# Two expert tiles held for the first gather of layer 1, token places by row tile, extra tiles at pairs 5 and 10, finer waits in the attention

## What was changed

In layer 1 the last two tiles that fit into the slots ahead of the first gather, (1, 1, 0) and (1, 1, 1), are issued only once the first gather has landed; before, only the second of them was held, and until the gather was issued. The places are computed for row tiles 0 to 2 and then for tile 3, with the rank of tile 3 and the totals in banks of their own, and the table product takes the two parts one after the other; it now stands ahead of the second key quarter, with the totals behind it. In layer 0 the last row tile's layer norm is finished ahead of its router choice, in layer 1 behind it, as before. The extra key tile moves from pair 3 to pair 5, the extra value tile from pair 8 to pair 10. The scores of the first two heads wait for their own keys and queries alone, one output product moves behind the last transposes, and the first output projection takes the high parts of the attention's output one by one.

```diff
@@ -59,14 +59,15 @@
 SPATIAL_AT = 2
 MIXED_ORDER = (4, 5, 6, 7, 0, 1, 2, 3)
 
-O_BEFORE = {6: (0, 1), 7: (2, 3)}
+O_BEFORE = {6: (0, 1), 7: (2,)}
+O_AFTER = range(3, KD)
 
 WO_ORDER = ((0, 0), (1, 0), (0, 1), (1, 1), (2, 0), (2, 1), (3, 0), (3, 1))
 ROUTE_FIRST, ROUTE_AT = (0, 1), (3, 0)
 ROUTE_NEXT, ROUTE_NEXT_AT = 2, (3, 1)
 LAST = TT - 1
 
-LOOP_TILES = {3: "k", 8: "v"}
+LOOP_TILES = {5: "k", 10: "v"}
 LOOP_TILE = {"k": 1, "v": 0}
 V_SLOT, ROUTER_PAIR = 2, 5
 ROUTER_PARTS = GROUPS + 1
...
@@ -74,7 +75,7 @@
 MID_FILLS = (3, 2)
 END = PAIRS - 1
 END_BANKS = (BC0, BC1, BX, BHA, BHB, BT, BY0, BC0)
-HELD_TILE = (1, 1, 1)
+HELD_TILES = ((1, 1, 0), (1, 1, 1))
 
 def schedule():
 
...
@@ -218,7 +219,7 @@
             for n in O_BEFORE.get(j, ()):
                 job("o", l, n)
             job("pt", l, j)
-        for n in range(4, 8):
+        for n in O_AFTER:
             job("o", l, n)
         job("ln_cols", l)
         proj_rows(l, "wo")
...
@@ -230,11 +231,15 @@
         xt_jobs(3 * l + 2, [LAST])
         job("route", l, LAST)
         job("rank", l)
+        job("last", l)
         quarter(0)
+        job("table", l)
+        job("total", l)
         quarter(1)
-        job("table", l)
         quarter(2)
         quarter(3)
+        if l == 0:
+            turn[0] += BANKS - 2
         for p in range(PAIRS):
             moe_tiles(l, p, range(PAIR_TILES))
         moe_jobs(l)
...
@@ -729,8 +733,8 @@
                     slot, _, free = tile_slots[name]
                     wait_free(free)
                     p, j = name[2:]
-                    if (l, p, j) == HELD_TILE:
-                        sp.wait_ge(gather_begun, l + 1)
+                    if (l, p, j) in HELD_TILES:
+                        sp.wait_ge(*main[l].gathered_by(0))
                     load = load_columns if p == END and j >= 4 else load_halves if p in HALVED else load_moe
                     load(l, moe_view(slot), j, 2 * p, 2 * p + 1, landed[slot])
                 else:
...
@@ -770,16 +774,16 @@
 
             known = set()
 
-            def split_product(dst, tile, x_known, operands, w_low_last=False, as_they_come=False):
+            def split_product(dst, tile, x_known, operands, w_low_last=False, as_they_come=None):
 
                 number = split_number(*tile)
                 passes = ((0, 0), (1, 0), (0, 1)) if w_low_last else ((0, 0), (0, 1), (1, 0))
                 for n, (x_low, w_low) in enumerate(passes):
                     if n == 0 or x_low:
                         x_known(x_low)
-                    for i, k in enumerate(MIXED_ORDER if as_they_come and n == 0 else range(KD)):
+                    for i, k in enumerate(MIXED_ORDER if as_they_come == ("mix", 0) and n == 0 else range(KD)):
                         if as_they_come and n == 0:
-                            pe.wait_ge(hi_set, highs_done["mix", 0] - KD + i + 1)
+                            pe.wait_ge(hi_set, highs_done[as_they_come] - KD + i + 1)
                         if k % split_chunks == 0 and not x_low and (number, w_low, k) not in known:
 
                             known.add((number, w_low, k))
...
@@ -897,7 +901,7 @@
                     if what == "mix" and l == 0 and (t, c) == MEMT_AT:
                         transpose_mem()
                     rows((what, l, t, c), (what, l, c), parts_, t, lambda low: x_known(low, t, c),
-                         as_they_come=(what, l, t, c) == ("mix", 0, *ROWS_ORDER[0]))
+                         as_they_come={("mix", 0, 0, 0): ("mix", 0), ("wo", l, 0, 0): ("o", l)}.get((what, l, t, c)))
 
             def split_keys(c):
                 turn = split_number("k", 0, c) % 2
...
@@ -1020,11 +1024,13 @@
                         continue
                     for m in range(4):
                         columns(("q", l, c, m), ("q", l, c), m, xt_known(site))
-                for c in range(2):
+                def heads_known(c):
                     for j in range(4 if (l, c) == (1, 0) else 2):
                         wait_drained(pe, "k", l, c, j)
                     for m in range(4):
                         wait_drained(pe, "q", l, c, m)
+
+                heads_known(0)
                 scores(l, 0)
                 scores(l, 1)
                 def outputs(ns):
...
@@ -1040,6 +1046,8 @@
                         mm.then_inc(done, 1)
 
                 for j in range(8):
+                    if j + 2 == TT:
+                        heads_known(1)
                     if j + 2 < 8:
                         scores(l, j + 2)
                     if j in O_BEFORE and O_BEFORE[j][0] == 0:
...
@@ -1049,14 +1057,12 @@
                     outputs(O_BEFORE.get(j, ()))
                     pe.wait_ge(p_ready, 8 * l + j + 1)
                     transposes(("pt", l, j), [work[:, j % 2, q * P:(q + 1) * P] for q in range(4)])
-                outputs(range(4, 8))
+                outputs(O_AFTER)
 
                 def mixed(low, t, c):
                     if (t, c) != ROWS_ORDER[0]:
                         return
-                    if not low:
-                        pe.wait_ge(hi_set, highs_done["o", l])
-                    else:
+                    if low:
                         for n in range(8):
                             wait_drained(pe, "o", l, n)
                 pe.wait_ge(ln_rows_landed, 32 * (l + 1))
...
@@ -1083,25 +1089,31 @@
 
             def rank(l):
 
+                one = lambda t: chosen[:, t * EXPERTS:(t + 1) * EXPERTS]
+                pe.wait_ge(chosen_ready, TT * l + LAST)
                 dst, done = begin("rank", l)
-                pe.wait_ge(chosen_ready, TT * l + 3)
-                one = lambda t: chosen[:, t * EXPERTS:(t + 1) * EXPERTS]
                 pe.matmul(dst[:, 0:3 * EXPERTS], before[:, :], chosen[:, 0:3 * EXPERTS], start=True, stop=False)
                 pe.matmul(dst[:, EXPERTS:3 * EXPERTS], ones[:, :], chosen[:, 0:2 * EXPERTS], start=False, stop=False)
-                pe.matmul(dst[:, 2 * EXPERTS:3 * EXPERTS], ones[:, :], one(0), start=False, stop=False)
-                last, total = (dst[:, n * EXPERTS:(n + 1) * EXPERTS] for n in (3, 4))
-                for t in range(3):
-                    for whole in (last, total):
-                        pe.matmul(whole, ones[:, :], one(t), start=False, stop=False)
+                pe.matmul(dst[:, 2 * EXPERTS:3 * EXPERTS], ones[:, :], one(0), start=False, stop=True).then_inc(done, 1)
+                last, known_last = begin("last", l)
+                for t in range(LAST):
+                    pe.matmul(last[:, 0:EXPERTS], ones[:, :], one(t), start=(t == 0), stop=False)
+
                 def late():
-                    pe.wait_ge(chosen_ready, TT * l + 4)
-                    pe.matmul(last, before[:, :], one(3), start=False, stop=False)
-                    pe.matmul(total, ones[:, :], one(3), start=False, stop=True).then_inc(done, 1)
+                    pe.wait_ge(chosen_ready, TT * l + TT)
+                    pe.matmul(last[:, 0:EXPERTS], before[:, :], one(LAST), start=False, stop=True).then_inc(known_last, 1)
                 return late
 
-            def by_block(dst, slots, values):
-
-                for n in range(2 * TT):
+            def total(l):
+                dst, done = begin("total", l)
+                for t in range(TT):
+                    mm = pe.matmul(dst[:, 0:EXPERTS], ones[:, :], chosen[:, t * EXPERTS:(t + 1) * EXPERTS],
+                                   start=(t == 0), stop=(t == LAST))
+                mm.then_inc(done, 1)
+
+            def by_block(dst, slots, values, ns=range(2 * TT)):
+
+                for n in ns:
                     t, c = n // 2, n % 2
                     for h in range(2):
                         mm = pe.matmul(dst[h * SLOTS:(h + 1) * SLOTS, :], slots[:, t, c, :], values(t, c, h),
...
@@ -1110,9 +1122,11 @@
 
             def slot_table(l):
 
-                pe.wait_ge(place_ready, l + 1)
                 dst, done = begin("table", l)
-                by_block(dst[:, 0:PAIRS], at_slot, lambda t, c, h: at_num[:, t, c, h:EXPERTS:2]).then_inc(done, 1)
+                for part, ns in enumerate((range(2 * LAST), range(2 * LAST, 2 * TT))):
+                    pe.wait_ge(place_ready, 2 * l + part + 1)
+                    mm = by_block(dst[:, 0:PAIRS], at_slot, lambda t, c, h: at_num[:, t, c, h:EXPERTS:2], ns)
+                mm.then_inc(done, 1)
 
             def gate_table(l):
 
...
@@ -1310,8 +1324,9 @@
                 rank_late = rank(l)
                 quarter(0)
                 rank_late()
+                slot_table(l)
+                total(l)
                 quarter(1)
-                slot_table(l)
                 quarter(2)
                 quarter(3)
                 experts(l)
...
@@ -1459,7 +1474,7 @@
                           bank("pt", l, j).rearrange("p (h m s) -> p h m s", h=2, m=MT))
                     if j + 2 < 8:
                         exps(j + 2)
-                high_outputs(range(4, 8))
+                high_outputs(O_AFTER)
```

(47 more changed lines are left out.)

## What the kernel has to compute

```python
ALPHA = (2.0 * DEPTH) ** 0.25          # DEPTH 2, SEQ 512, D_MODEL 1024, float32
def reference(x, mem, ...):
    for l in range(DEPTH):             # even layer: pooling + spatial gating; odd: gated short convolution
        ...
        x = layer_norm(ALPHA * x + mix, ln_g[l, 0], ln_b[l, 0])
        xa = memory_cross_attn(x, mem, wq_x[l], wk_x[l], wv_x[l], wo_x[l])
        x = layer_norm(ALPHA * x + xa, ln_g[l, 1], ln_b[l, 1])
        ff = hierarchical_moe(x, wr_group[l], br_group[l], wr_expert[l], br_expert[l], w1[l], w3[l], w2[l])
        x = layer_norm(ALPHA * x + ff, ln_g[l, 2], ln_b[l, 2])

def memory_cross_attn(x, mem, wq, wk, wv, wo):      # 256 memory tokens, 4 heads of 256
    ...
    s = jnp.einsum('bshd,bmhd->bhsm', q, k).astype(jnp.float32) / math.sqrt(XHEAD_DIM)
    p = jax.nn.softmax(s, axis=-1).astype(v.dtype)
    o = jnp.einsum('bhsm,bmhd->bshd', p, v).reshape(B, S, D)
    return o @ wo

def hierarchical_moe(x, wr_g, br_g, wr_e, br_e, w1, w3, w2):   # 4 groups of 8 experts
    ...
    g_sel = jnp.argmax(logits_g, axis=-1).astype(jnp.int32)
    ...
    top_v, top_i = lax.top_k(logits_e, TOP_K_INNER)             # 2
    expert_ids = g_sel[:, None] * EXPERTS_PER_GROUP + top_i.astype(jnp.int32)
    gates = (gate_g[:, None] * w_inner).astype(x.dtype)
    ...
    # each row goes to its 2 experts, and comes back weighed by its gates:
    # hid = silu(xblk @ w1[e]) * (xblk @ w3[e]); hid @ w2[e], with w1, w3 1024x512 and w2 512x1024
```

## Where the time went without the edit

| what | value |
|---|---|
| median of 3 runs | 1678.22 us (1671.43 to 1682.95) |
| the profiled execution, its time and its span | 1672.82 us, 1671.0 us |
| PE busy, DVE busy, ACT busy | 1568.9 us (94%), 704.6 us (42%), 340.1 us (20%) |
| chain that ended last | PE 75%, DMA 20% |
| expert products of layer 0, first to last group in the chain | 341.23 to 819.11 us |
| expert products of layer 1 | 1188.40 to 1643.88 us |
| PE waits of the attention: L1003 for ACT, L1038 for ACT | 1.8 us and 1.9 us, each in 2 waits of 0.9 us at most |

### Profiler output for the unedited kernel

One profiled execution on the slowest core, in us unless ns is written; L12 is line 12 of the kernel. 1 busy time (PEld: TensorE's weight loads), 2 busy tenths in 40 slices (PEclk: granted clock), 3 DMA queues, 4 the chain that ended last, 5 costly groups with the idle time before them and its releaser, 6 DMA issues.

```text
span 1671.0 us, 18261 instructions
## 1 busy us (share of the span) xinstructions
PE 1568.9 (94%) x7506; PEld 930.1 (56%) x7506; DVE 704.6 (42%) x1163; ACT 340.1 (20%) x532; POOL 91.3 (5%) x123
## 2 busy tenths in 40 slices
PE   8999999999999999899999999998699998989994
PEld 6879876844534334334478878867344343433432
DVE  4756345633233223233565266257333332323336
ACT  4234342111111111111231212331111111111110
POOL 3000000010100000000000001001100000000000
PEclk9999999999999999999999999999799999999998
DMA  9225411699999999999932222135799999999993
GB/s 312 84 94 177 151 51 65 272 383 419 367 427 427 421 425 427 426 429 423 351 138 91 99 101 71 56 131 232 300 421 428 426 425 428 427 426 427 426 421 137
DMA packets 74485, 490.52 MB, mean 294 GB/s; under 512 B 7536, under 2 KB 7648, under 8 KB 47776
## 3 DMA queue, kind: packets, MB, share of 16 engines
q1 hardware_dynamic: 65840, 468.73, 68.8%
q0 software_dynamic: 8560, 20.56, 3.5%
HBM read 491.36 MB, written 6.29 MB: 298 GB/s over the span
## 4 chain that ended last, share of the span: by engine, by line
PE 75%; DMA 20%; issue 2%; DVE 2%; ACT 1%; SPq 0%; POOL 0%; DVEq 0%; POOLq 0%
PE ps L788 28%; PE ps L1170 17%; DMA ring<-in_w_dram 11%; PE ps L1210 7%; DMA area_x<-in_w_dram 6%; PE ps L1160 3%; PE ps L1241 2%; PE ps L1242 2%; PE ps L1003 2%; PE ps L1038 2%; PE ps L940 2%; PE ps L1139 2%; PE ps L859 1%; PE ps L817 1%; PE ps L1197 1%
## 5 line engine op out<-in xcount | busy, mean ns | idle before, releaser
L1170 PE MATMUL ps<-ring,area_b 128*64 128x512 f32 x1424 | 401.0, 601 | 27.8 <-DMA ring<-in_w_dram 17.9
L1170 PEld LDWEIGHTS ps<-ring,area_b 128*64 128x64 f32 x1424 | 130.2, 138 | 225.3 <-issue 225.3
L1980 DVE TENSOR_TENSOR area_a<-area_a,ps 64x512 f32<-64x512 f32 x64 | 69.3, 1082 | 413.4 <-ACT area_a L1475 413.2
L1210 PE MATMUL ps<-ring,area_a 128*64 128x512 f32 x736 | 198.4, 595 | 0.0
L2000 DVE TENSOR_TENSOR xs<-xs,ps 128x512 f32<-128x512 f32 x240 | 151.2, 683 | 28.1 <-PE ps L1242 26.4
L1615 DVE TENSOR_TENSOR w_lo<-ring,w_hi 128x2048 fp32r<-128x2048 f32 x50 | 112.2, 2288 | 101.5 <-ACT w_hi L1357 101.5
L1475 ACT ACTIVATE area_a<-ps 64x512 f32<-64x512 f32 x64 | 37.8, 591 | 509.5 <-PE ps L1170 455.9
L1987 DVE SCALAR_TENSOR_TENSOR y_lo<-ps,gate_of,y_hi 128x512 fp32r<-128x512 f32 x64 | 48.1, 751 | 199.3 <-ACT y_hi L1484 199.3
L1170 PE MATMUL ps<-area_x,area_b 128*64 128x512 f32 x272 | 120.1, 594 | 3.0 <-DMA ring<-in_w_dram 3.0
L1210 PEld LDWEIGHTS ps<-ring,area_a 128*64 128x64 f32 x736 | 60.9, 137 | 95.9 <-issue 95.9
L1241 PE MATMUL ps<-y_hi,selector 128*128 128x512 f32 x256 | 110.5, 431 | 3.1 <-DVE y_lo L1987 3.1
(11 more groups left out here) (260 smaller groups left out, 1952.3 us busy)
## 6 DMA issues: line engine op xcount, KB each, us to landing
ring<-in_w_dram SPq DMA_DIRECT2D x135, 2048.0 KB, 22.8
area_x<-in_w_dram SPq DMA_DIRECT2D x23, 2048.0 KB, 22.5
ring<-in_w_dram SPq DMA_DIRECT2D x36, 1024.0 KB, 12.2
area_kv<-in_w_dram SPq DMA_DIRECT2D x10, 2048.0 KB, 24.5
ring<-in_w_in_odd_dram SPq DMA_DIRECT2D x6, 2048.0 KB, 9.2
ring<-in_wk_x_dram SPq DMA_DIRECT2D x4, 2048.0 KB, 8.1
ring<-in_wv_x_dram SPq DMA_DIRECT2D x4, 2048.0 KB, 11.7
ring<-in_wq_x_dram SPq DMA_DIRECT2D x4, 2048.0 KB, 8.1
```

What stands on the lines that cost most here:

```text
L1170: mm = pe.matmul(dst[half * SLOTS:(half + 1) * SLOTS, :], xgt[:, k, b * SLOTS:(b + 1) * SLOTS], w[half][:, k * HID:(k + 1) * HID], start=( ...
L1210: mm = pe.matmul(dst[b * SLOTS:(b + 1) * SLOTS, :], hidt[b][:, q, :], w[b][:, q * D + h * HALF:q * D + (h + 1) * HALF], start=(q == 0), st ...
L1980: dve.tensor_tensor(hid[b].rearrange("s (q p) -> s p q", q=4), silu_sb.rearrange("s (p q) -> s p q", q=4), ps[SLOTS:P, H_BANKS[b], :].rear ...
```

## On the chip

The kernel now needs 0.91% less time.

The changed kernel takes 1663.54 us (median of 7 runs, 1662.58 to 1665.24); the kernel before, in the same rounds, took 1678.63 us (7 runs, 1671.43 to 1687.56). The ratio is 0.9909, 95% interval 0.9889 to 0.993: 15.1 us less, with 12 to 19 us inside the interval. The forecast was 1667 us, range 1657 to 1677.

A forecast was written before the change was run, and what follows sets the result against it. Expert-stage loads were taken as the limit (six tiles about 29.5 us a pair, TensorE about 27). Gains of 6.5 + 2 + 3 - 0.7, about 11 us from 1678, gave 1667 us, range 1657 to 1677.

The forecast's parts named there:

- the term for the start of layer 1's experts: Layer 1 start: with both tiles held, store and gather shorten and loading goes on without a pause; gain 6 to 7 us.
- the term for the attention: Attention: waits of scores and outputs go, and part of the one ahead of the projection; 3 us for both layers.
- the loss put down to the router: Layer 0: key quarters hold TensorE until about 339 anyway; the wait for the last places ahead costs 0.5 to 1 us.
- both collisions: Layer 1: store (7.22 us) and first gather (8.50 us) beside expert tiles; estimated 3.5 to 4 and near 3.69 us when held.
- the loading of the two held tiles: Layer 1: gather lands near 1177, the two held tiles then load until about 1187, first slot free near 1185.
- the ninth tile: Layer 1 expert loads: it starts at 1187 instead of 1193.6, with loading going on without a pause.
- two waits of 0.9 us per layer and part of a third: Attention: waits of the scores and of the outputs, 0.9 us each per layer, and part of that ahead of the projection.
- the wait for the last places: Layer 0, ahead of the key quarters that hold TensorE until about 339: costs 0.5 to 1 us.
- the forecast 2 us: Layer 0 experts: key tile at pair 5 uses up TensorE's lead there; loss of 10% of 20 us of DMA goes.
- The rival with a slower end: Layer 1: DMA idles during the gather, store and gather no shorter, stream starts 8 us late; 1683 us; no own chance given.
- the other gains of 4.3 us: Terms outside layer 1's start: 2 us from the key tile's move, 3 us from attention, less 0.7 us in layer 0.

The follow-up runs named there:

- the router part alone: Changed kernel with tile holding, extra tiles and attention put back, keeping router, rank, place, table parts and layer 0's norm order: 1675.35 us, ratio 0.9986 of before.

## Looking back

### Why the prediction was right in sum, and which of its terms were wrong

The forecast was that the kernel's 1678 us fall by 11 us, and 15.1 us were measured (1663.54 against 1678.63 us, ratio 0.9909, 0.9889 to 0.993), inside the range of 1657 to 1677. That it came out near is partly luck: the term for the start of layer 1's experts was too large by about 2 us, the term for the attention too small by 2.7 us, and the loss put down to the router did not show.

**The main cause** is two parts. Finer waits in the attention, alone, made 1671.05 of 1678.25 us (ratio 0.9965); holding two expert tiles of layer 1 until the first gather has landed, alone, made 1672.32 of 1678.25 us (0.9961). Together they made 1670.44 of 1678.44 us (0.9942). That is 8 to 10 of the 15 us. With the extra tiles' move added the kernel took 1665.50 of 1678.72 us (0.9933), and with all parts 1663.58 (0.9908). From traces the three account for 5.7 + 4.5 + 2.3 = 12.5 us, inside the interval of the measured difference (12 to 19 us). The last 2 to 3 us are not assigned; the router part is what is left to account for them, and that isn't shown.

**Layer 1 start: mechanism right, size too large.** The forecast was that both collisions go, the store's and the gather's, that TensorE starts 8 us earlier, and that 6 to 7 us of it stay. TensorE starts 7.8 us earlier (70.6 instead of 78.4 us after the projection's start). The store lands after 2.9 us instead of 7.2, the gather is issued 4.6 us after the store instead of 8.1, now held up by the router's table and not by the store, and the gather takes 4.13 instead of 8.50 us. But 4.5 us stay (528.6 against 533.1 us for the stage, over eleven traces). The step that was mis-sized is the loading of the two held tiles: the forecast took them as alone on the DMA and both loaded 10 us after the gather's landing, so that the ninth tile would load from then on. They landed 12 and 17 us after it. A second gather, the next norm's gains and shifts (2 x 512 KB) and a third gather go in the same stretch, and the ninth tile is issued 8.8 us after the landing. Before, the second gather and the gains went beside one tile, which landed at about 1185.3, and the third gather behind it; no further tile was issued until 1193.57, so that the pause absorbed them all; with the pause gone they take time from tiles. By bytes, holding loses 4.5 us of DMA time ahead of the gather and wins 7.8 us behind it. No run left these transfers out, so that they make up the shortfall is worked out from the bytes, not shown alone. The Trainium skill says in DMA: Bandwidth & Descriptors, section Issuing engines are not separate DMA queues, that transfers begun by SyncE and GpSimd run on the same 16 engines and interleave. The traces agree: the same gather took 4.0 to 4.2 us with no tile beside it (six traces), 8.2 to 8.5 us beside one (four) and 11.4 us beside two (one).

**Held until the landing, not until the issue.** With both tiles held only until the gather was issued, the kernel took 1676.46 of 1678.44 us (0.9982, interval 0.9963 to 1.0001), and the stage was 533.5 us, as without any more holding (531.5 to 534.9 us). The forecast had not separated the two. By the kernels' times alone they are not told apart (held until the landing, alone: 0.9961, 0.9939 to 0.9983); by the traces the landing is what counts, with TensorE starting after 70.7 against 79.6 us.

**Attention: the term was mis-added.** The forecast named two waits of 0.9 us per layer and part of a third, and then wrote 3 us for both layers; the two named waits alone make 3.6 us. TensorE's gaps were 34.28 - 31.89 = 2.39 us in each layer's stretch, and each stretch fell from 34.28 to 31.42 us: 5.7 us together. It came through (3.4 to 8.4 us with this part alone), although the expert stages behind are limited by loads. The reason is that those loads move with the projection: in layer 1 the first of them is issued 44.1 us after the projection's start in both kernels.

**Layer 0, router: a loss was forecast, and none is resolved.** The forecast was that table and store come earlier, that TensorE doesn't, and that the wait for the last places costs 0.5 to 1 us. Both medians point the other way, neither clear of noise: the router part alone took 1675.35 against 1678.25 us (ratio 0.9986, 0.9967 to 1.0006), and taking it out of the whole change made 1665.50 against 1663.58 us. That TensorE doesn't start earlier was right, and what the forecast left out is the granted clock of the key quarters. In three of four traces with this part the experts of layer 0 begin about 81 us after the projection's start, against 77.4 to 78.8 without; in these three TensorE waits 1.7 us for the last places and the last three key quarters then take 11.8 to 12.4 us (granted clock 0.84 over the 13.8 us of products behind that wait, in the kernel with the router part alone). In the fourth it waits 0.8 us, the quarters take 10.4 us at a granted clock of 1.00, and the experts begin at 77.9.

**Extra tiles: the forecast 2 us agree with the traces and are not resolved in the times.** The forecast was that moving the extra key tile from pair 3 to pair 5 wins 2 us and moving the value tile nothing. The layer 0 stage shrank by 2.3 us on average over the traces; the place was right too, since a stretch with a DMA share of 0.90 became 1.01. Alone the gain was not resolved (ratio 0.9997, 0.9977 to 1.0018); taken out of the whole change it cost 4.2 us by the medians (1667.77 against 1663.58). That the value tile gives nothing was not tried by itself; the bytes show no lead arising at its pairs.

**The rival with a slower end**, that the tiles start late and neither store nor gather shortens, fell: the store went from 7.2 to 2.9 us and the gather from 8.5 to 4.1. Its end of 1683 us was mis-added: 1678 + 8 less the other gains of 4.3 us is 1682.

### What to carry to other kernels

When a stage is limited by loads, keep account of bytes, not of the engine's start: list everything that will use the DMA in a pause before you count the pause as won. Try holding prefetches until a small transfer that everything waits for has landed, and not only until it is issued; here the first brought the start 7.7 us forward and the second none of it. Expect to keep less than the earlier start (4.5 of 7.8 us here). For waits, take the stretch's length minus TensorE's busy time as a first estimate (2.39 us here, where 2.86 were won), once per layer, and multiply by the layers.

### What the runs showed of the hardware that was not expected

The gather of one pair's rows stretched with every 2,048 KB tile issued beside it: 4.1, 8.5 and 11.4 us with none, one and two. The 512 KB store of the last rows took 7.2 us behind tiles still loading and 2.9 us without.

The granted clock of TensorE differs between executions in places where the work is the same, and costs microseconds. The second pass of layer 1's first query product took 7.36 us before and 9.58 us in the profiled run of after. The windows around it, first before and then after:

```profile
1036.00:1044.00 8.00, 8.00 (x38) 6.66 (x38) 6.23 (x3) 0.19 (x1) 0.00 (x0) 1.00 0.64 217
```

```profile
1030.00:1040.00 10.00, 10.00 (x36) 8.09 (x36) 5.37 (x3) 0.00 (x0) 0.00 (x0) 0.74 0.80 281
```

A mean of 0.74 means that part of the stretch ran at 1.2 GHz and the rest at 2.4. Two pauses of 0.74 us for transposed rows stand ahead of that pass in both kernels, so the pauses alone don't decide it. The pass and the end of the one ahead of it were slow in five of the eleven traces, by about 3.2 us together each time, with and without the change. In the router of layer 0 the last three key quarters took 10.44 us in one execution of the changed kernel, after a pause of 0.78 us for the places. In the second the pause was 1.66 us, and they took 12.36 us:

```profile
324.24 1.60 PE ps L1119 x32
325.85 1.85 PE ps L1110 x8
327.70 12.36 PE ps L934 x48
```

The windows behind the pause, in the first execution and then in the second:

```profile
324.50:331.30 6.80, 6.74 (x62) 6.21 (x63) 5.33 (x28) 0.58 (x3) 1.93 (x2) 1.00 1.01 421
324.20:331.00 6.80, 6.76 (x48) 6.09 (x49) 4.33 (x24) 0.00 (x0) 1.97 (x2) 0.53 1.02 428
```

The shorter pause had a slower first key quarter ahead of it (5.39 us, in a stretch with a granted clock of 0.70) and the longer one a fast quarter (3.70 us at 1.00). So TensorE came late to the places in the one and early in the other.

So single traces of one kernel differ by 3 us in a stage (545.9 and 549.1 us for layer 0's experts, which begin 77.9 and 81.1 us after the projection's start), more than the extra tiles' move is worth. The profiled pair showed 9.4 us where the medians showed 15; the slow pass, which the trace of after has and that of before hasn't, is 3.2 us of that, and the rest is not traced. The kernel before scattered by 11 to 16 us in every group, the changed one by 2.7 and 5.6 us. The cause of that difference stays open: the parts alone scattered by 6.2 to 13.3 us, and the whole change without its router part by 10.4 us.
